# Routed experts: weights as the stationary operand of the gate and up matmuls

**Profile.** How to read it: one execution, slowest core, us unless ns; L and a number is a source line. 1 busy time by engine, 2 the same in 40 slices (tenths; PEclk the granted TensorE clock), 3 DMA queues, 4 the chain that set the end, 5 groups by cost and what they waited for, 6 DMA issues and landing times.

```text
span 2503.8 us, 36046 instructions
## 1 busy us (share of the span) xinstructions
PE 2251.3 (90%) x12408; PEld 1693.5 (68%) x12409; DVE 1522.7 (61%) x2157; ACT 986.8 (39%) x1420; POOL 521.6 (21%) x529
## 2 busy tenths in 40 slices
PE   6979999989889978999896999999999999999992
PEld 2644444566766634678654888888888888888882
DVE  1149999946565658444763676657556665646655
ACT  2231112322222222323123666657556665646643
POOL 0000000012222100000002333334433433333340
PEclk8979999878998979999998999999999999999996
DMA  7010000000000032222513899979878887878964
GB/s 258 1 67 1 34 34 34 0 1 1 1 1 1 1 118 101 102 101 80 221 49 143 276 306 288 282 190 350 243 228 272 275 280 233 283 222 251 311 161 158
DMA packets 121842, 372.83 MB, mean 149 GB/s; under 512 B 16435, under 2 KB 22702, under 8 KB 121774
## 3 DMA queue, kind: packets, MB, share of 16 engines
q1 hardware_dynamic: 90462, 279.09, 29.5%
q0 software_dynamic: 30160, 88.64, 16.9%
q10 hardware_dynamic: 1152, 4.19, 0.4%
HBM read 321.01 MB, written 71.83 MB: 157 GB/s over the span
## 4 chain that ended last, share of the span: by engine, by line
PE 72%; DMA 12%; DVE 6%; issue 3%; ACT 3%; POOL 2%; ACTq 1%; PEld 0%; POOLq 0%; SPq 0%; PEldq 0%; DVEq 0%
PE psum L942 64%; DMA arena<-xn_tokens,idx_now 10%; PE psum L1387 4%; POOL arena L543 2%; DMA arena<-in_ada_w_dram 1%; PE psum L1402 1%; DVE arena L1555 1%; ACT arena L619 1%; PE psum L1249 1%; DVE m L1554 1%; DVE arena L1645 1%; PE psum L1099 1%; ACT wh L619 1%; PEld psum L942 0%; ACT wh_d L619 0%
## 5 line engine op out<-in xcount | busy, mean ns | idle before, releaser
L942 PE MATMUL psum<-arena 128*128 128x128 f32 (+7 forms) x3600 | 919.9, 410 | 54.4 <-ACT arena L619 18.8
L942 PEld LDWEIGHTS psum<-arena 128*128 128x128 f32 (+3 forms) x3600 | 534.6, 191 | 427.4 <-issue 349.4
L619 ACT ACTIVATE arena<-psum 128x512 f32<-128x512 f32 (+4 forms) x367 | 239.2, 654 | 676.0 <-PE psum L942 458.6
L1912 DVE SCALAR_TENSOR_TENSOR arena<-arena,psum 128x128 f32<-128x128 f32 x204 | 70.6, 347 | 271.8 <-ACT arena L910 271.2
L1875 DVE TENSOR_TENSOR wl<-raw,wh 128x2048 fp32r<-128x2048 f32 x96 | 216.6, 2284 | 13.2 <-DMA moe_sum<-arena 13.2
L942 PE MATMUL psum<-wl,xT_high 128*128 128x256 f32 x1632 | 212.3, 283 | 0.0
L603 POOL DMA_INDIRECT moe_sum<-arena,idx_out x104 | 183.4, 1763 | 138.9 <-ACT arena L619 74.2
L942 PEld LDWEIGHTS psum<-wl,xT_high 128*128 128x128 f32 x1632 | 203.2, 192 | 0.0
L598 POOL TENSOR_TENSOR idx_out<-arena,idx_zero 128x1 int32<-128x1 int32 x104 | 94.9, 913 | 424.5 <-DMA moe_sum<-arena,idx_out 424.3
L619 ACT ACTIVATE wh<-raw 128x2048 fp32r<-128x2048 f32 x96 | 180.0, 1913 | 0.5 <-PEq L1392 0.5
L1554 DVE MAX8 m<-arena 128x8 f32<-128x384 f32 (+5 forms) x192 | 171.4, 893 | 5.3
(11 more groups left out here) (319 smaller groups left out, 2973.2 us busy)
## 6 DMA issues: line engine op xcount, KB each, us to landing
raw<-in_exp_w_gate_dram SPq DMA_DIRECT2D x64, 1024.0 KB, 7.4
raw<-in_exp_w_up_dram SPq DMA_DIRECT2D x64, 1024.0 KB, 9.5
raw<-in_exp_w_down_dram SPq DMA_DIRECT2D x64, 1024.0 KB, 13.4
arena<-in_ada_w_dram SPq DMA_DIRECT2D x12, 2048.0 KB, 7.9
arena<-in_w_in_dram SPq DMA_DIRECT2D x5, 2048.0 KB, 7.8
arena<-in_x_dram SPq DMA_DIRECT2D x16, 512.0 KB, 11.2
wo<-in_w_out_dram SPq DMA_DIRECT2D x2, 2048.0 KB, 11.5
x_rows<-arena SPq DMA_DIRECT2D x8, 512.0 KB, 12.5
```

What stands on the lines that cost most here:

```text
L619: return act.activation(out_, in_, ACT.Copy, **kw)
L942: return pe.matmul(out_, lhsT, rhs, start=first, stop=last)
L1912: stt(out=hme[:, k * P:(k + 1) * P], in0=sge[:, k * P:(k + 1) * P], scalar=tf[:, bass.ds((b0 + b) * 2 + 5, 1)], in1=bank(BGU[k])[:, P:2 * ...
```

**Old kernel.**

| | before |
|---|---|
| device time, median of 3 runs | 2500.57 us (2497.84 to 2502.05) |
| the profiled execution | 2505.83 us, span 2503.8 us |
| PE busy | 2251.3 us, 90% |
| PE weight load busy | 1693.5 us, 68% |
| DVE busy | 1522.7 us, 61% |
| ACT busy | 986.8 us, 39% |
| POOL busy | 521.6 us, 21% |
| from 1400 to 2400 us: PE busy | 946 of 1000 us |
| from 1400 to 2400 us: granted TensorE clock, DMA share | 1.00, 0.84 to 0.93 |

**Reference program.**

```python
N_EXPERTS = 64; TOP_K = 8; D_EXPERT = 256; MOE_BLOCK = 128      # D_MODEL = 1024

def expert_block(args):
    tok, gt, e = args
    xb = jnp.take(xt, tok, axis=0, mode="fill", fill_value=0)
    hb = jax.nn.silu(xb @ w_gate[e]) * (xb @ w_up[e])
    return (hb @ w_down[e]) * gt[:, None].astype(xb.dtype)
```

**Change tried.** The gate and up matmuls swap their operands: a 128x128 piece of the gate or up weights is stationary and the 128 activation columns stream, so a result has the hidden units on partitions and the tokens along the row. Each matmul writes 128 columns instead of 256, and there are twice as many. The hidden block comes out turned, and the two transposes are dropped; ScalarE makes the high part of the hidden block from the block itself. The gate factor of a row is applied no longer in the hidden product on VectorE, but in ScalarE's copy of the block's output.

```diff
@@ ScalarE, per block @@
-                    copy(ysb[:, bass.ds(((g + 1) & 1) * D, D)], bank(5, 2)).then_inc(s_y_ready, 1)
+                    copy(ysb[:, bass.ds(((g + 1) & 1) * D, D)], bank(5, 2), scale=tf[:, bass.ds(g * 2 + 3, 1)]).then_inc(s_y_ready, 1)
...
                     for k in range(2):
-                        act.wait_ge(s_hT_full, 2 * g + (k + 1))
-                        copy(hTh[:, k * P:(k + 1) * P], bank(3 + k)[:, 0:P]).then_inc(s_hT_ready, 1)
+                        act.wait_ge(s_hm_ready, 2 * g + (k + 1))
+                        copy(hTh[:, k * P:(k + 1) * P], hme[:, k * P:(k + 1) * P]).then_inc(s_hT_ready, 1)
@@ TensorE, per block @@
                         for f in range(2):
                             for k in range(NK):
-                                mm(out_gu[f], xh[:, K(k)], guh[:, k, :, K(f)], k == 0, False)
+                                for n in range(2):
+                                    mm(out_gu[f][:, n], guh[:, k, n, K(f)], xh[:, K(k)], k == 0 and n == 0, False)
                         pe.wait_ge(s_xT_dve, g + 1)
                         for f in range(2):
                             for k in range(NK):
-                                mm(out_gu[f], xl[:, K(k)], guh[:, k, :, K(f)], False, False)
+                                for n in range(2):
+                                    mm(out_gu[f][:, n], guh[:, k, n, K(f)], xl[:, K(k)], False, False)
                         pe.wait_ge(s_split_gu, quad * 4 + (i + 1))
                         for f in range(2):
                             for k in range(NK):
-                                ins = mm(out_gu[f], xh[:, K(k)], gul[:, k, :, K(f)], False, k == NK - 1)
+                                for n in range(2):
+                                    ins = mm(out_gu[f][:, n], gul[:, k, n, K(f)], xh[:, K(k)], False, k == NK - 1 and n == 1)
                             ins.then_inc(s_gu_full, 1)
                         pe.wait_ge(s_gathered, 16 * g + 32)
                         turn_x(0, 1, 2, 3)
-                        turn_h(g, 0)
                         turn_x(4, 5, 6, 7).then_inc(s_xg_read, 1)
-                        turn_h(g, 1)
@@ VectorE, per block @@
-                        stt(out=hme[:, k * P:(k + 1) * P], in0=sge[:, k * P:(k + 1) * P], scalar=tf[:, bass.ds((b0 + b) * 2 + 5, 1)],
-                            in1=bank(BGU[k])[:, P:2 * P], op0=ALU.mult, op1=ALU.mult).then_inc(s_hm_ready, 1)
+                        tt(hme[:, k * P:(k + 1) * P], sge[:, k * P:(k + 1) * P], bank(BGU[k])[:, P:2 * P], ALU.mult).then_inc(s_hm_ready, 1)
                     dve.wait_ge(s_hT_ready, 2 * g + 2)
-                    turned = bank(3, 2).rearrange("p (b n) -> p b n", n=HALF)[:, :, 0:P]
-                    two = lambda a: a.rearrange("p (k n) -> p k n", k=2)
-                    rest(two(hTl), turned, two(hTh)).then_inc(s_hl_ready, 1)
+                    rest(hTl, hme, hTh).then_inc(s_hl_ready, 1)
```

More of the change, by code:

```diff
@@ L201, in build @@
         tbl = at(128, COLS * 2).bitcast(I32)
+        tf = tbl.bitcast(F32)
         condrep = at(132, NK * P).rearrange("p (k n) -> p k n", k=NK)
@@ L927, in _ @@
             act.sem_inc(s_paced, 1)
-            copy(ysb[:, bass.ds(((total + 1) & 1) * D, D)], bank(5, 2)).then_inc(s_y_ready, 1)
+            copy(ysb[:, bass.ds(((total + 1) & 1) * D, D)], bank(5, 2), scale=tf[:, bass.ds(total * 2 + 3, 1)]).then_inc(s_y_ready, 1)
             act.activation(epsc[:, 2:3], epsc[:, 0:1], ACT.Copy).then_inc(s_y_ready, 1)
@@ L1398, in _ @@
             K = lambda k: slice(k * P, (k + 1) * P)
-            def turn_h(g, k):
-                pe.wait_ge(s_hm_ready, 2 * g + (k + 1))
-                pe.transpose(bank(3 + k)[:, 0:P], hme[:, K(k)], ident[:, :]).then_inc(s_hT_full, 1)
             with pe.Fori(0, NE // 4) as quad:
@@ L1875, in rest @@
                 return tt(out_, x_, high.bitcast(F32), ALU.subtract)
-            tf = tbl.bitcast(F32)
             def low(i, cols, high, ready):
```

**After the run.** Run time went up by 16.5%.

The change makes the kernel slower. Timed together, the kernel after takes 2911.45 us (median of 4 runs, 2897.77 to 2919.22) and the kernel before 2499.2 us (2491.97 to 2502.05): ratio 1.165, 95% interval 1.161 to 1.169.

A forecast was written before the change was run, and what follows sets the result against it. TensorE was taken to bound the routed experts: 10.85 - 5.75 - 0.22 = 4.9 us a block, times 102 = 498 us more, about 40 us of idle back, giving 2960 us, range 2850 to 4200.

The forecast's parts named there:

- The step that carried the sum: Gate and up matmuls of the routed experts: each 128-column weight load takes 0.113 us, 96 of them 10.85 us a block.
- What dropping the two transposes gives back: Hidden block on TensorE: the two transposes that go save 0.11 us each, 0.22 us a block.
- Idle time hidden by longer blocks: TensorE in the routed experts: longer blocks hide 39 us of waits for gathered rows and short ScalarE waits, about 40 us.
- The short waits: TensorE's short waits on ScalarE, hidden by longer blocks; counted with the gathered-row wait in about 40 us back.
- The gate factor: Moves from a 0.35 us VectorE operation to a copy made anyway; neither on TensorE's path.
- The rival with four chances in ten: Narrow float32r matmuls fall back to plain float32 passes, about 0.22 us each, 21 to 22 us a block, near 4100 us.
- The other side: Gate and up loads stay hidden, narrow matmuls cost 0.056 us, 5.4 us a block, kernel near 2440 us; faster given 0.04.

**Why the prediction was right.**

The main cause of the 412 us: the change doubles the number of 128-column weight loads of the gate and up matmuls, from 48 to 96 a block, and TensorE takes 0.1115 us for each. Before, such a load ran beside a matmul of 256 columns that itself took 0.12 us, and was nearly free; beside 128 columns it is the longer of the two. Three runs show it. With stationary pieces of 64 columns, which leaves out half of the hidden units, and as many matmuls and streamed columns, the spacing fell to 0.060 us and the kernel to 2482.9 us. With whole pieces and half of the streamed columns the spacing stayed at 0.112 us wherever the granted clock was 1.00. With the old operand roles and the 256-column matmuls merely cut in two, the spacing was the same 0.1115 us and the kernel took 2951.7 us.

- The step that carried the sum, that the load paces narrow matmuls: right. It read 0.113 us from float32 matmuls of 64 columns in the trace before, and 0.1115 us was measured; 10.85 us a block forecast, 10.7 found.
- What dropping the two transposes gives back: 0.22 us a block forecast from their starts alone. This term was too small: the stretch of all transposes of a block shrank by 0.39 us, from 1.21 to 0.82, so 40 us in all instead of 22. With the old operand roles in narrow matmuls, where the two transposes stay, the kernel ended 40 to 48 us above the changed one.
- Idle time hidden by longer blocks: 40 us forecast, 49.6 us found, and that the two are near is partly luck. The wait for gathered rows, 39.3 us, was to go; 18.0 us of it stayed, the wait for the first gather, ahead of which there is no block. The short waits, which the forecast put at next to nothing, made up for it: those on ScalarE's copies of the weights fell from 21.6 to 3.0 us, and 11.4 us of idle time put down to issue went.
- The gate factor: forecast as worth nothing. VectorE's product stays and gets 60 ns shorter, twice a block, and ScalarE's copy gets some 90 ns longer. With it moved alone the kernel took 2494.0 us beside 2497.7, ratio 1.000 (0.997 to 1.003).
- The rival with four chances in ten, that a narrow float32r matmul falls back to plain float32's passes at about 0.22 us each and ends near 4100 us, did not happen: 0.1115 us each. Nor does a narrow one take two passes: 128 columns stream within 0.060 us when the load is half as long.
- The other side, that the loads stay hidden, with spacing 0.056 us and 2440 us: the loads of 128 columns did not stay hidden. With loads of 64 columns the kernel had nearly that spacing, 0.060 us, and still took 2482.9 us. Its waits for gathered rows were 60.6 us, against 39.3 before the change.

The sum was 49 us too high (2960 against 2911): 14 us by the pace of the load (10.85 against 10.71 us a block), 17 by the transposes, 10 by the idle time. The rest is rounding and the spread of the runs (21 us between the fastest and the slowest of the kernel after). The range up to 4200 us was wide for the rival that did not come.

The Trainium skill, in "TensorE: Matmul & The Clock Gate", section "LDWEIGHTS (loading the stationary operand)", gives a load's time as its columns divided by 1.2, in ns; an estimate by it is 107 for 128 columns and 53 for 64. At granted clock 1.00 the traces come near it, with 111.5 and 58 to 60 ns between matmuls. At 0.50 the matmuls with 128-column loads were 213 ns apart, twice the estimate, and there the measurement decides.

The same page, section "Weight-path perf modes — Fast Weight Load (FWL) and DoubleRow", says that the faster way to load weights is not used for FP32 inputs. No run here compares types.

**What to carry to other kernels.**

Count loads as well as columns: where each matmul brings its own stationary piece, the spacing in the runs here fits the longer of load and stream. In float32r at granted clock 1.00 a 128-column piece cost 0.1115 us whether 128 or 64 columns streamed, about what 256 streamed columns cost (0.12 us). So the swap of operands, which halves the stream to 128 columns and doubles the number of loads, nearly doubled the time of these matmuls (10.7 us a block against 5.75). A swap that also saves transposes is worth what their stretch measures (0.39 us a block here), set against 48 more loads (5.0 us). To find out which of the two binds, halve one size at a time and read the spacing of the starts at one granted clock. The mean duration of a matmul hid it here, 276 ns after and 283 before, and so did the busy share of the loads, 98% of the matmuls' busy time after and 96% before.

**What the runs showed of the hardware.**

The granted clock fell in a stream of matmuls without a gap. A window of the run with half the streamed columns, then one of the kernel after (us, busy us of PE, PEld, DVE, ACT and POOL, granted clock, DMA share, GB/s):

```profile
1400.00:1800.00 400.00, 400.00 (x2185) 381.20 (x2184) 136.61 (x116) 134.34 (x152) 62.65 (x73) 0.66 0.51 155
```

```profile
1400.00:1600.00 200.00, 199.32 (x1612) 189.03 (x1612) 104.98 (x90) 102.09 (x117) 51.21 (x54) 1.00 0.77 239
```

With 64 columns streamed against 128-column loads, TensorE was busy 400.00 of 400.00 us in each of five windows from 1400 to 3400 us, at 0.65 or 0.66 in all of them, and the kernel took 3627.4 us, though it streams half the columns of the kernel after, which ran at 1.00 in the same stage. In the blocks read it was 0.50 from 1906 to 1913 us, in the narrow matmuls, 0.56 from 1913 to 1919, in the transposes and the 512-column down matmuls, and 1.00 from 1919 to 1923. With 64 streamed columns and 64-column loads it was 0.91 to 0.97 in the experts, against 0.97 to 1.00 with 128 streamed columns and the same loads. So a kernel that leaves out part of the stream to test it may meet another clock. That the thinner stream lowers the clock is inferred from one profiled execution of each kernel; no run shows why.

The load's pace follows the granted clock. At 0.50 the same pair of 128-column load and 64-column stream took 0.213 us, at 1.00 0.112 us.
